# The wide matmuls read and write their columns from the last to the first

## The chip, the cores and the metric

The kernel runs on one core of a Trainium2 chip. The time is what the device takes for one execution of the whole program, in microseconds (us); lower is better. A kernel's figure is the median of several runs.

## The reference

The reference computes three transformer layers, in float32, for 256 tokens of width 2048: a mixed block (stick-breaking attention, latent attention with rotary positions, two sigmoid gates, then a feed-forward part of 5632), an attention layer with grouped keys and a gate, and a retention layer. Nearly all of its arithmetic is products of the 256 tokens with a weight matrix:

```
u = rms_norm(h, norm_pre_mix)
proj = u @ w_in
...
gu = rms_norm(h, norm_pre_ffn) @ w_gate_up
g, up = gu[..., :D_FF], gu[..., D_FF:]
h = h + rms_norm((silu(g) * up) @ w_down, norm_post_ffn)
...
proj = h @ attn_w_in_2
...
proj = x @ ret_w_in_2
...
return (o * silu(g)) @ ret_w_out_2
```

## The kernel before, in words

The weights come in 852 **units** of 128 partitions x 1024 float32 (512 KB; some are narrower), in the order of the program (`UNITS`), through four slots. For each unit SyncE loads `raw`, ScalarE rounds it to `whi` (L1012), and VectorE takes the rest, `wlo = raw - whi` (L1616; POOL does it for a few units at the joints between stages). The activations are split in the same way into a high and a low part (`xh` and `xl`, `osh` and `osl`, `yTh` and `yTl`, `latTh` and `latTl`).

TensorE then multiplies. The stationary operand is a block of 128 features x 128 tokens of the activations, the moving operand is a strip of the weights, 512 columns wide (448 for the latent projections, 384 for `w_uq`), and the product goes to one bank of PSUM with as many columns, where it accumulates. Each product is three matmuls, issued by the helper `three` (L428): high by high (L430), high by low (L431), low by high (L432). A unit holds two strips, there are two blocks of tokens, so a unit takes 2 x 2 x 3 = 12 wide matmuls. Each matmul loads its stationary operand anew (LDWEIGHTS, which the profile shows as PEld).

Four places in the program issue them:

- `unit` (L434): the products with `w_in`, `w_uq`, `w_o_sb` and `w_o_mla`, `w_gate_up`, `a_w_in` and `r_w_in`; it waits for `lo_done` once per unit and then issues the 12.
- `by_tile` and `body`, inside `rows`: the products with `w_out`, `w_down`, `a_w_out` and `r_w_out`, into all eight banks.
- `first_units`: the first four units of the feed-forward and of the attention layer, one block of tokens after the other.
- the loop for `w_ukv` (8 units, 96 matmuls), which calls `three` by itself.

`three` also serves the small products of the attention and of the retention (`sb_logits`, `mla_values` and their like, 64 to 512 columns), and the transposes are matmuls of 128 columns. The two lines that matter are these: the moving operand and the bank are plain ascending slices,

```
last = three(acc[:, pair, t, 0:width], sh[:, kt0 + k, tok], sl[:, kt0 + k, tok],
             whi[:, slot, k * width:(k + 1) * width], wlo[:, slot, k * width:(k + 1) * width],
```

Of the kernel before, what the change touches and what calls it, by code (L numbers as in the profile page):

```python
# [46 lines left out]
CW = 512  # L47
# [23 lines left out]
def repeat(eng, n, body, own=None, last=False):  # L71


    if own:
        own.enter()
    body(0)
    if own:
        own.measured()
    end = n - 1 if last else n
    if end > 1:  # L80
        with eng.Fori(1, end) as i:
            if own:
                own.at(i)
            body(i)
    if last:
        if own:
            own.at(n - 1)
        body(n - 1)
    if own:
        own.leave(n)  # L90
# [40 lines left out]
def slot_of(base, i, per):  # L131

    return base % R, base // R + i * (per // R), base + i * per


def build(nc, x, xT, positions, g_pre, w_in, b_gate, g_lat, w_uq, w_ukv, w_o_sb, w_o_mla, w_out, g_post_mix,
# [4 lines left out]
    with ExitStack() as ctx:  # L141
# [12 lines left out]
        def put(name, shape, dt):  # L154
            t = place(name, shape, dt, top[0])
            n = 4
            for s in shape[1:]:
                n *= s
            top[0] += -(-n // 32) * 32
            return t  # L160

        raw = put("raw", [P, R, UE], F32)
        whi = put("whi", [P, R, UE], F32R)
        wlo = put("wlo", [P, R, UE], F32R)
        xh = put("xh", [P, DK, TOK], F32R)
        xl = put("xl", [P, DK, TOK], F32R)
# [120 lines left out]
        acc = ctx.enter_context(nc.psum_tensor("acc", [P, 2, T, CW], F32))  # L287
        aux = ctx.enter_context(nc.psum_tensor("aux", [P, 4, CW], F32))

        banks = [acc[:, 0, 0], acc[:, 0, 1], acc[:, 1, 0], acc[:, 1, 1], aux[:, 0], aux[:, 1], aux[:, 2], aux[:, 3]]  # L290
# [4 lines left out]
        def sem(name):  # L295
            if name not in names:
                names[name] = ctx.enter_context(nc.semaphore(name))
            return names[name]
# [126 lines left out]

        @block.tensor
        def _(pe):
            def three(dst, lh, ll, rh, rl, start, stop):  # L428

                pe.matmul(dst, lh, rh, start=start, stop=False, skip_group_check=True)  # L430
                pe.matmul(dst, lh, rl, start=False, stop=False, skip_group_check=True)  # L431
                return pe.matmul(dst, ll, rh, start=False, stop=stop, skip_group_check=True)  # L432

            def unit(base, i, per, pair, kt0, restart=None, sh=xh, sl=xl, width=CW):  # L434


                slot, turn, n = slot_of(base, i, per)
                pe.wait_ge(lo_done, n + 1)
                for k in range(2):
                    for t in range(T):  # L440
                        tok = slice(t * P, (t + 1) * P)
                        last = three(acc[:, pair, t, 0:width], sh[:, kt0 + k, tok], sl[:, kt0 + k, tok],
                                     whi[:, slot, k * width:(k + 1) * width], wlo[:, slot, k * width:(k + 1) * width],
                                     start=k == 0 and kt0 in (0, restart), stop=False)
                last.then_inc(used, 1)

            def turn_blocks(src, blocks, bank0=0):
# [7 lines left out]
            def rows(name, n_kt, sh, sl, free, turned):  # L455

                def by_tile(i):


                    for t in range(T):
                        tok = slice(t * P, (t + 1) * P)
                        for half in range(2):
                            if i == 0 and t == 0:
                                free(half)
                            for c in range(2):
                                cols = slice(c * CW, (c + 1) * CW)
                                for k in range(2):
                                    slot, turn, n = slot_of(UNITS[name] + 4 * i + 2 * k + half, 0, 4)  # L470
                                    if t == 0 and c == 0:
                                        pe.wait_ge(sem(name + "_stage"), i * 2 + k + 1)
                                        pe.wait_ge(lo_done, n + 1)
                                    buf = (2 * i + k) % 4
                                    last = three(banks[4 * t + 2 * half + c], sh[:, buf, tok], sl[:, buf, tok],
                                                 whi[:, slot, cols], wlo[:, slot, cols], start=i == 0 and k == 0, stop=False)
                                    if t == 1 and c == 1 and k == 0:
                                        last.then_inc(used, half + 1)
                                if (t, half, c) == (1, 1, 1):
                                    last.then_inc(used, 1)  # L480
                                elif i:
                                    last.then_inc(sem("bank_done"), 1)
                        if i == 0 and t == 0:
                            turned()

                def body(i):

                    for k in range(4):
                        pe.wait_ge(sem(name + "_stage"), i * 4 + k + 3)
                        for half in range(2):  # L490
                            slot, turn, n = slot_of(UNITS[name] + 4 + 2 * k + half, i, 8)
                            pe.wait_ge(lo_done, n + 1)
                            for c in range(2):
                                for t in range(T):
                                    tok = slice(t * P, (t + 1) * P)
                                    cols = slice(c * CW, (c + 1) * CW)
                                    buf = (k + 2) % 4
                                    last = three(banks[4 * t + 2 * half + c], sh[:, buf, tok], sl[:, buf, tok],
                                                 whi[:, slot, cols], wlo[:, slot, cols], start=False, stop=False)
                            last.then_inc(used, 1)  # L500
                by_tile(0)
                repeat(pe, (n_kt - 4) // 4, body)
                by_tile(n_kt // 2 - 1)

            def turned(name, c):

                pe.wait_ge(sem(name + "_evA"), c + 1)
                pe.wait_ge(sem(name + "_evD"), c + 1)  # L510
                at_least(pe, sem(name + "_cpA"), c)
                at_least(pe, sem(name + "_cpD"), c)
# [37 lines left out]
            for c in range(2):  # L550
                pe.wait_ge(sem("qkv_evA"), 7 + c - 1)
                pe.wait_ge(sem("qkv_evD"), 7 + c - 1)
                for u in range(8):
# [7 lines left out]
                    if c == 0 and u == 6:  # L561
# [3 lines left out]
                        for t in range(T):  # L565
                            last = pe.transpose(aux[:, 1, t * P:(t + 1) * P], krot[:, t], ident[:])
# [36 lines left out]
            for c in range(4):  # L603
# [6 lines left out]
                for u in range(2):  # L610
                    slot, turn, n = slot_of(UNITS["ukv"] + 2 * c + u, 0, 4)
                    pe.wait_ge(lo_done, n + 1)
                    for k in range(2):
                        for t in range(T):
                            tok = slice(t * P, (t + 1) * P)
                            last = three(acc[:, c % 2, t], latTh[:, 6 + 2 * u + k, tok], latTl[:, 6 + 2 * u + k, tok],
                                         whi[:, slot, k * CW:(k + 1) * CW], wlo[:, slot, k * CW:(k + 1) * CW],
                                         start=u == 0 and k == 0, stop=False)
# [148 lines left out]
            def first_units(name, phase, done):  # L767

                turn_tile(0, done, name)
                for t in range(T):  # L770
                    if t == 1:
                        turn_tile(1, done, name)
                    tok = slice(t * P, (t + 1) * P)
                    for u in range(4):
                        slot, turn, n = slot_of(UNITS[phase] + u, 0, 4)
                        if t == 0:
                            pe.wait_ge(lo_done, n + 1)
                        if u % 2 == 0:
                            pe.wait_ge(sem(name + "_xlo"), 4 * t + u // 2 + 1)
                        for k in range(2):  # L780
                            last = three(acc[:, 0, t], xh[:, 2 * u + k, tok], xl[:, 2 * u + k, tok],
                                         whi[:, slot, k * CW:(k + 1) * CW], wlo[:, slot, k * CW:(k + 1) * CW],
                                         start=u == 0 and k == 0, stop=False)
                        if t == 1:
                            last.then_inc(used, 1)


            def up_turn(j):
# [3 lines left out]
                turn_blocks(s0, 4).then_inc(sem("up_tr"), 1)  # L792

            first_units("ffn", "up", "mixer_done")

            def up(i):
# [17 lines left out]


            first_units("a", "aqkv", "ffn_done")

            def a_turn(c):
# [99 lines left out]
            def ag_turned():  # L918
# [3 lines left out]
                pe.wait_ge(sem("ag_cpD"), 4)  # L922
            rows("aout", DK, osh3, osl3, ag_free, ag_turned)
            first_units("r", "ret", "attn_done")


# [1512 lines left out]
```

## Time and profile before

| | us |
|---|---|
| median of 3 runs | 2578.68 (2576.73 to 2579.38) |
| the profiled execution, its own time | 2576.4 |
| its span, first to last instruction | 2574.1 |

| engine | busy, us | share of the span |
|---|---|---|
| PE (matmul) | 2508.1 | 97% |
| PEld (weight load) | 2089.1 | 81% |
| DVE (VectorE) | 1531.4 | 59% |
| ACT (ScalarE) | 1224.2 | 48% |
| POOL (GpSimd) | 57.1 | 2% |

The 2.3 us between the profiled execution's time and its span lie before the first and after the last instruction. A row of the timeline gives the start of an instruction, its duration, engine, line, operation, the tiles it writes and reads, and its shape. Matmuls are pipelined: the next starts before the one before it has ended, so the distance between two starts tells how fast TensorE takes them, and the duration of one does not. The granted clock is a share of TensorE's full speed: 1.00 is 2.4 GHz, 0.50 is 1.2 GHz.

### The profile page before, as it was taken

To read this page: it belongs to the slowest core of one execution; us is meant where nothing else is said; L and a number is where in the kernel's file an instruction comes from. 1 tells how busy PE (TensorE), PEld (TensorE's weight loads), DVE (VectorE), ACT (ScalarE), POOL (GpSimd) and SP (SyncE) were. 2 spreads that over 40 slices of the span, in tenths; PEclk is the share of its full clock that TensorE was granted. 3 is DMA by queue.
4 is the path that set the end of the run, shared out by engine and by line. 5 is a ranking of instruction groups with operands and counts; after the bars stand their busy time and mean duration, and the time that the engine had idled before them with its cause. 6 is when DMAs were issued, how large, how long until landed. Compare 5 with 4: busy or idle time off the path is not lost.

```text
span 2574.1 us, 33845 instructions
## 1 busy us (share of the span) xinstructions
PE 2508.1 (97%) x11598; PEld 2089.1 (81%) x11598; DVE 1531.4 (59%) x2119; ACT 1224.2 (48%) x1543; POOL 57.1 (2%) x50
## 2 busy tenths in 40 slices
PE   8999999999999999999999999998999999999997
PEld 6888888787788888887888788887788888888885
DVE  5557656565744444445555787656756566666456
ACT  5455775534544444444444445553444444444442
POOL 0000000000100000000000100001000000000001
PEclk9999999999999999999999999999999999999998
DMA  8666555675566666665665554455556555555663
GB/s 269 174 187 187 174 178 174 234 240 184 158 206 187 188 189 188 192 188 181 194 191 176 177 187 142 131 174 162 178 173 185 177 180 179 172 179 171 216 192 123
DMA packets 215301, 472.19 MB, mean 183 GB/s; under 512 B 14688, under 2 KB 26016, under 8 KB 213920
## 3 DMA queue, kind: packets, MB, share of 16 engines
q1 hardware_dynamic: 205248, 445.70, 56.9%
q10 hardware_dynamic: 7904, 14.68, 1.6%
q0 software_dynamic: 2048, 10.53, 1.1%
q8 instruction: 55, 0.90, 0.1%
q14 instruction: 46, 0.38, 0.0%
HBM read 464.57 MB, written 6.29 MB: 183 GB/s over the span
## 4 chain that ended last, share of the span: by engine, by line
PE 91%; DVE 4%; ACT 2%; issue 2%; DMA 1%; ACTq 0%; DVEq 0%; SPq 0%; POOLq 0%
PE acc L430 25%; PE acc L432 25%; PE acc L431 25%; PE aux L430 5%; PE aux L432 5%; PE aux L431 5%; PE aux L451 1%; ACT whi L1012 1%; DMA raw<-w_o_sb 1%; DMA xT_raw<-xT 0%; DVE stats L2227 0%; DVE h L2217 0%; DVE wlo L1616 0%; DVE h L2239 0%; DVE rs_t L1667 0%
## 5 line engine op out<-in xcount | busy, mean ns | idle before, releaser
L1616 DVE TENSOR_TENSOR wlo<-raw,whi 128x1024 fp32r<-128x1024 f32 x840 | 1022.4, 1224 | 934.4 <-ACT whi L1012 930.6
L1012 ACT ACTIVATE whi<-raw 128x1024 fp32r<-128x1024 f32 x852 | 900.7, 1060 | 1181.7 <-PE acc L432 840.8
L430 PE MATMUL acc<-whi,xh 128*128 128x512 f32 (+1 forms) x2336 | 921.3, 394 | 15.8 <-DVE xl L1676 11.3
L432 PE MATMUL acc<-whi,xl 128*128 128x512 f32 (+1 forms) x2336 | 912.1, 390 | 0.0
L431 PE MATMUL acc<-wlo,xh 128*128 128x512 f32 (+1 forms) x2336 | 911.8, 390 | 0.0
L430 PEld LDWEIGHTS acc<-whi,xh 128*128 128x128 f32 x2336 | 441.8, 189 | 105.5 <-DVE xl L1676 11.7
L432 PEld LDWEIGHTS acc<-whi,xl 128*128 128x128 f32 x2336 | 441.2, 189 | 91.1
L431 PEld LDWEIGHTS acc<-wlo,xh 128*128 128x128 f32 x2336 | 442.1, 189 | 86.6
L430 PE MATMUL aux<-whi,osh 128*128 128x512 f32 x432 | 168.4, 390 | 3.5 <-DVE agT L2160 0.9
L430 PE MATMUL acc<-whi,osh 128*128 128x512 f32 x432 | 168.8, 391 | 2.1 <-DVE s L2041 0.7
L432 PE MATMUL acc<-whi,osl 128*128 128x512 f32 x432 | 168.2, 389 | 0.0
L432 PE MATMUL aux<-whi,osl 128*128 128x512 f32 x432 | 168.1, 389 | 0.0
L431 PE MATMUL acc<-wlo,osh 128*128 128x512 f32 x432 | 168.1, 389 | 0.0
L431 PE MATMUL aux<-wlo,osh 128*128 128x512 f32 x432 | 168.1, 389 | 0.0
L430 PEld LDWEIGHTS acc<-whi,osh 128*128 128x128 f32 x432 | 81.1, 188 | 21.1 <-issue 2.5
L430 PEld LDWEIGHTS aux<-whi,osh 128*128 128x128 f32 x432 | 81.1, 188 | 20.9 <-ACT mixT L1298 1.1
L432 PEld LDWEIGHTS aux<-whi,osl 128*128 128x128 f32 x432 | 81.1, 188 | 17.1
L432 PEld LDWEIGHTS acc<-whi,osl 128*128 128x128 f32 x432 | 81.1, 188 | 17.1
L431 PEld LDWEIGHTS aux<-wlo,osh 128*128 128x128 f32 x432 | 81.1, 188 | 16.7
L431 PEld LDWEIGHTS acc<-wlo,osh 128*128 128x128 f32 x432 | 81.1, 188 | 16.6
L430 PE MATMUL acc<-whi,yTh 128*128 128x512 f32 x128 | 50.9, 398 | 2.5 <-DVE s L1951 2.5
L396 POOL TENSOR_TENSOR wlo<-raw,whi 128x1024 fp32r<-128x1024 f32 x12 | 30.8, 2586 | 992.9 <-ACT whi L1012 992.8
(375 smaller groups left out, 1796.2 us busy)
## 6 DMA issues: line engine op xcount, KB each, us to landing
raw<-r_w_in SPq DMA_DIRECT2D x192, 512.0 KB, 3.7
raw<-w_gate_up SPq DMA_DIRECT2D x176, 512.0 KB, 3.6
raw<-w_in SPq DMA_DIRECT2D x112, 512.0 KB, 3.7
raw<-w_down SPq DMA_DIRECT2D x88, 512.0 KB, 4.2
raw<-a_w_in SPq DMA_DIRECT2D x80, 512.0 KB, 3.7
raw<-r_w_out SPq DMA_DIRECT2D x64, 512.0 KB, 4.4
raw<-w_out SPq DMA_DIRECT2D x32, 512.0 KB, 4.5
raw<-a_w_out SPq DMA_DIRECT2D x32, 512.0 KB, 4.6
```

The costliest lines, as they stand in the source:

```text
L396: nc.gpsimd.tensor_tensor(wlo[:, slot], raw[:, slot], whi[:, slot].bitcast(F32), ALU.subtract).then_inc(lo_done, 1)
L430: pe.matmul(dst, lh, rh, start=start, stop=False, skip_group_check=True)
L431: pe.matmul(dst, lh, rl, start=False, stop=False, skip_group_check=True)
L432: return pe.matmul(dst, ll, rh, start=False, stop=stop, skip_group_check=True)
L451: last = pe.transpose(aux[:, bank0 + b // 2, (b % 2) * TOK + t * P:(b % 2) * TOK + (t + 1) * P], src[:, t, b * P:(b + 1) * P], ident[:])
L1012: A(whi[:, slot], raw[:, slot], ACT.Copy).then_inc(hi_done, 1)
L1616: V.tensor_tensor(wlo[:, slot], raw[:, slot], f32(whi[:, slot]), ALU.subtract).then_inc(lo_done, 1)
```

## The change

A new helper `wide` does what `three` does, on views of the bank and of the two weight strips whose columns run backwards. `unit`, `by_tile`, `body` and `first_units` call it in place of `three`; the stationary operand is read as before. The loop for `w_ukv`, the small products and the transposes keep `three`, and stay ascending.

```
+            def wide(dst, lh, ll, rh, rl, start):
+
+                dst, rh, rl = dst[:, ::-1], rh[:, ::-1], rl[:, ::-1]
+                pe.matmul(dst, lh, rh, start=start, stop=False, skip_group_check=True)
+                pe.matmul(dst, lh, rl, start=False, stop=False, skip_group_check=True)
+                return pe.matmul(dst, ll, rh, start=False, stop=False, skip_group_check=True)
+
...
-                        last = three(acc[:, pair, t, 0:width], sh[:, kt0 + k, tok], sl[:, kt0 + k, tok],
-                                     whi[:, slot, k * width:(k + 1) * width], wlo[:, slot, k * width:(k + 1) * width],
-                                     start=k == 0 and kt0 in (0, restart), stop=False)
+                        last = wide(acc[:, pair, t, 0:width], sh[:, kt0 + k, tok], sl[:, kt0 + k, tok],
+                                    whi[:, slot, k * width:(k + 1) * width], wlo[:, slot, k * width:(k + 1) * width],
+                                    start=k == 0 and kt0 in (0, restart))
...
-                                    last = three(banks[4 * t + 2 * half + c], sh[:, buf, tok], sl[:, buf, tok],
-                                                 whi[:, slot, cols], wlo[:, slot, cols], start=i == 0 and k == 0, stop=False)
+                                    last = wide(banks[4 * t + 2 * half + c], sh[:, buf, tok], sl[:, buf, tok],
+                                                whi[:, slot, cols], wlo[:, slot, cols], start=i == 0 and k == 0)
```

`body` and `first_units` change in the same way. The number of instructions, their order on every engine and every wait are the same; in the program as built the first wide matmul reads `whi` with a step of -1 from element 511 (before: +1 from element 0) and writes its bank with a step of -1 from the bank's element 511. Column c of the strip still goes to column c of the bank, and for each column the products are added in the same order.

## Rows read from the trace of the kernel before

**Rows 1.** Page: the span, and each engine's busy time, share and instructions.
```profile
span 2574.1 us, 33845 instructions
...
PE 2508.1 (97%) x11598; PEld 2089.1 (81%) x11598; DVE 1531.4 (59%) x2119; ACT 1224.2 (48%) x1543; POOL 57.1 (2%) x50
```
**Rows 2.** Page: the chain of work that ended last, by engine, then by line.
```profile
PE 91%; DVE 4%; ACT 2%; issue 2%; DMA 1%; ACTq 0%; DVEq 0%; SPq 0%; POOLq 0%
PE acc L430 25%; PE acc L432 25%; PE acc L431 25%; PE aux L430 5%; PE aux L432 5%; PE aux L431 5%; PE aux L451 1%; ACT whi L1012 1%; DMA raw<-w_o_sb 1%; DMA xT_raw<-xT 0%; DVE stats L2227 0%; DVE h L2217 0%; DVE wlo L1616 0%; DVE h L2239 0%; DVE rs_t L1667 0%
```
**Rows 3.** Timeline, PE, 512 columns, full clock: start us, duration us, what.
```profile
1000.00 0.39 PE L432 MATMUL acc<-whi,xl 128*128 128x512 f32 x1
1000.23 0.39 PE L430 MATMUL acc<-whi,xh 128*128 128x512 f32 x1
...
1002.72 0.39 PE L432 MATMUL acc<-whi,xl 128*128 128x512 f32 x1
```
**Rows 4.** Timeline, PE, 448 columns, latent projections.
```profile
127.91 0.36 PE L430 MATMUL acc<-whi,xh 128*128 128x448 f32 x1
...
130.95 0.36 PE L430 MATMUL acc<-whi,xh 128*128 128x448 f32 x1
```
**Rows 5.** Timeline, PE, 384 columns, product with w_uq.
```profile
211.82 0.33 PE L432 MATMUL acc<-whi,latTl 128*128 128x384 f32 x1
...
212.86 0.33 PE L432 MATMUL acc<-whi,latTl 128*128 128x384 f32 x1
```
**Rows 6.** Timeline, PE, 256 columns, retention scores.
```profile
2306.22 0.28 PE L430 MATMUL aux<-rqh 128*128 128x256 f32 x1
...
2307.18 0.28 PE L432 MATMUL aux<-rqh,rql 128*128 128x256 f32 x1
```
**Rows 7.** Timeline, PE, 512 columns, in the half-clock stretch of rows 8.
```profile
1801.77 0.63 PE L431 MATMUL acc<-wlo,xh 128*128 128x512 f32 x1
...
1805.61 0.63 PE L431 MATMUL acc<-wlo,xh 128*128 128x512 f32 x1
```
**Rows 8.** Windows: stretch, its length, engines' busy us, granted clock (PEclk), DMA share, GB/s.
```profile
1000.00:1003.00 3.00, 3.00 (x15) 2.49 (x14) 1.23 (x1) 1.34 (x2) 0.00 (x0) 1.00 0.57 177
...
1793.00:1805.00 12.00, 7.47 (x25) 6.36 (x26) 11.86 (x23) 3.95 (x6) 4.82 (x3) 0.50 0.38 114
```
**Rows 9.** Groups by form, PE: the wide matmuls (count, busy us, mean ns, idle before).
```profile
L430 PE MATMUL acc<-whi,xh 128*128 128x512 f32 x2240 | 886.1, 396 | 15.8 <-DVE xl L1676 11.3 <-DVE xl L1984 2.2 <-DVE xl L1979 2.1
...
L430 PE MATMUL acc<-whi,osh 128*128 128x512 f32 x432 | 168.8, 391 | 2.1 <-DVE s L2041 0.7 <-DVE s L1956 0.5 <-issue 0.4
L430 PE MATMUL aux<-whi,osh 128*128 128x512 f32 x432 | 168.4, 390 | 3.5 <-DVE agT L2160 0.9 <-DVE rgT L2320 0.9 <-DVE mixT L1937 0.9
...
L430 PE MATMUL acc<-whi,yTh 128*128 128x512 f32 x128 | 50.9, 398 | 2.5 <-DVE s L1951 2.5
...
L430 PE MATMUL acc<-whi,xh 128*128 128x448 f32 x96 | 35.2, 366 | 0.0
...
L430 PE MATMUL acc<-whi,latTh 128*128 128x384 f32 x48 | 16.2, 338 | 0.0
```
**Rows 10.** Page: the weights' two splits, on DVE and ACT.
```profile
L1616 DVE TENSOR_TENSOR wlo<-raw,whi 128x1024 fp32r<-128x1024 f32 x840 | 1022.4, 1224 | 934.4 <-ACT whi L1012 930.6
L1012 ACT ACTIVATE whi<-raw 128x1024 fp32r<-128x1024 f32 x852 | 900.7, 1060 | 1181.7 <-PE acc L432 840.8
```
**Rows 11.** Page: GB/s that the DMA engines moved, in 40 equal slices of the span.
```profile
GB/s 269 174 187 187 174 178 174 234 240 184 158 206 187 188 189 188 192 188 181 194 191 176 177 187 142 131 174 162 178 173 185 177 180 179 172 179 171 216 192 123
```

More of the change, by code:

```diff
@@ L497, in body @@
                                     buf = (k + 2) % 4
-                                    last = three(banks[4 * t + 2 * half + c], sh[:, buf, tok], sl[:, buf, tok],
-                                                 whi[:, slot, cols], wlo[:, slot, cols], start=False, stop=False)
+                                    last = wide(banks[4 * t + 2 * half + c], sh[:, buf, tok], sl[:, buf, tok],
+                                                whi[:, slot, cols], wlo[:, slot, cols], start=False)
                             last.then_inc(used, 1)
@@ L780, in first_units @@
                         for k in range(2):
-                            last = three(acc[:, 0, t], xh[:, 2 * u + k, tok], xl[:, 2 * u + k, tok],
-                                         whi[:, slot, k * CW:(k + 1) * CW], wlo[:, slot, k * CW:(k + 1) * CW],
-                                         start=u == 0 and k == 0, stop=False)
+                            last = wide(acc[:, 0, t], xh[:, 2 * u + k, tok], xl[:, 2 * u + k, tok],
+                                        whi[:, slot, k * CW:(k + 1) * CW], wlo[:, slot, k * CW:(k + 1) * CW],
+                                        start=u == 0 and k == 0)
                         if t == 1:
```

## The prediction

> **What bounds the kernel now.** I read the page's shares first, then the chain, and then the timeline, since the busy time of a matmul does not say how fast TensorE takes them. The page has PE busy for 97% of the span, no other engine over 59% but PE's own weight loads [rows 1]. The chain that ended last runs through PE for 91% of the span, through DVE, ACT, DMA and issue for the other 9%, and the lines on it are the three of `three` [rows 2]. So what a wide matmul costs goes to the end one for one. What it costs is the distance between starts. At full clock 12 matmuls of 512 columns start in 2.72 us, **226.7 ns** each, while the row of each gives 0.39 us [rows 3]; of 448 columns 15 start in 3.04 us, 202.7 ns [rows 4]; of 384 columns 6 in 1.04 us, 173.3 ns [rows 5]; of 256 columns 8 in 0.96 us, 120 ns [rows 6].
>
> From 256 to 512 columns that is 106.7 ns for 256 columns, or 0.417 ns for one, which is a column per cycle of 2.4 GHz. 512 columns at that rate are 213.3 ns, so each matmul carries **13.3 ns** beside its columns (16.0 at 448, 13.3 at 384 and 256). In a stretch with a granted clock of 0.50 [rows 8] 9 matmuls of 512 columns start in 3.84 us, 426.7 ns each [rows 7]: exactly 512 cycles of 1.2 GHz, and the 13.3 ns are gone. The reader is to see two things: at full clock the array takes a column per cycle, so nothing that feeds it or takes its results may fall under that rate; and a fixed gap at every switch from one matmul to the next shows only there.
>
> **The change part by part.** Nothing is moved: instructions, order and waits are the same on each engine. So no wait gets another cover, and everything hangs on one unknown, what a wide matmul costs when its moving operand and its bank are walked with a step of -1. The trace of before has no descending operand, so the cost must be bounded.
>
> How many there are: the groups hold 2240 + 432 + 432 + 128 = 3232 products of 512 columns, 96 of 448 and 48 of 384 [rows 9], each of three matmuls (the groups of L431 and L432 have the same counts): 9696, 288 and 144 matmuls, **10,128** in all. At the distances above they take 9696 x 226.7 + 288 x 202.7 + 144 x 173.3 ns = 2198.1 + 58.4 + 25.0 = 2281.5 us of the 2574.1. The 96 for `w_ukv`, the small products and the transposes don't change.
>
> *From below:* the most that a backward walk could give back is the fixed gap. If it went: 9696 x 13.3 + 288 x 16.0 + 144 x 13.3 ns = 129.0 + 4.6 + 1.9 = 135.5 us less. The columns can't be taken faster than one per cycle.
>
> *From above:* the nearest row for a stream that runs at half the rate is the half-clock one, 426.7 ns for 512 columns [rows 7]; with 373.4 for 448 and 320.0 for 384 by the same proportion, it is 9696 x 200.0 + 288 x 170.7 + 144 x 146.7 ns = 1939.2 + 49.2 + 21.1 = 2009.5 us more.
>
> *The value I take: zero.* Each column is still one element from each partition and one to each, neighbours in memory follow each other as before, only mirrored; the first read starts at element 511 in place of 0. The same distance to a tenth of a ns per column at three widths that start at different places in a slot [rows 3 to 6] says that the rate does not hang on where a strip begins. The sum is 0, against the profiled execution's own 2576.4 us, which is 2.3 us under the median of the runs shown. I forecast that median's neighbourhood, **2578 us**. A measurement of this kernel tells about 0.2% from no change, 5.2 us, or 0.51 ns for each of the 10,128 matmuls: a very small price per matmul would already show.
>
> What lies beside PE hides nothing here and asks nothing: ACT's split takes 1060 ns and DVE's 1224 ns [rows 10] of the 12 x 226.7 = 2720 ns that PE needs for a unit, and they write slots of `whi` and `wlo` that PE is not reading. If PE went faster they would still have room.
>
> A page of the Trainium skill speaks against the change: "Advanced Engine Details and Errata", section PSUM Cachelines, gives PSUM lines of two float32 values and says that any non-contiguous access pattern slows matmuls significantly. It does not say whether a step of -1 counts as contiguous; if it doesn't, the first rival below is what it would make of this kernel. No row here shows a PSUM operand with another step than +1.
>
> **The rivals.**
>
> *The descending stream runs at half rate (slower).* At full clock the columns already come at exactly one per cycle with nothing to spare [rows 3, 6]. If whatever pairs neighbouring columns on the way in or out does so only for ascending ones, each column would take two cycles, and a matmul of 512 would have the 426.7 ns of the half-clock rows, though the granted clock stays at 1.00. Place: every wide matmul in `unit` and `rows`. Price: 2009.5 us, time 2576.4 + 2009.5 = **4586 us**. It decides as soon as a column takes over one cycle: 1% of the rate is 2.1 ns per matmul, 22 us. For it: the lack of slack. Against it: mirrored neighbours still share whatever line they lie in. Chance 0.18.
>
> *The switch gets dearer (slower).* The fixed gap depends on the start of the next stream; a start at the far end could lengthen it, say to twice: 135.5 us more, **2712 us**. From 0.51 ns on it shows. For it: the gap exists, and shows only at full clock. Against it: it is the same 13.3 ns at 256, 384 and 512 columns. Chance 0.12.
>
> *The gap shrinks (faster).* The gap is 13.3 ns at full clock and nothing at half clock [rows 3, 7], so it is some start-up with a time of its own that a slower array hides; if it belongs to how a stream of operands begins, the other direction could avoid it. All of it gone gives 2576.4 - 135.5 = **2441 us**. Nothing else would then stop it: a unit of 512 KB in 12 x 213.3 = 2560 ns is 205 GB/s, and the first slice moved 269 [rows 11]; DVE would be at 1531 of 2441 us. For it: there is something to win at every matmul. Against it: no row connects the gap with a direction. Chance 0.28.
>
> The Trainium skill, "TensorE: Matmul & The Clock Gate", in Part 1 on the gap between matmuls, states a floor of about 2.5 ns per matmul, hidden at the lower clock. By that figure the gap here could fall by some 10.8 ns, an estimate of 10,128 x 10.8 = 109 us less, near 2467 us. That the gap is hidden at half clock the trace shows too (426.7 ns); its size differs (13.3 ns).
>
> *The change doesn't do what it says.* Both sides could be folded back to ascending, being reversed alike. The program as built keeps the step of -1, so only the hardware could do that. The time would be that of no change, and the case is counted there.
>
> **How the numbers follow.** No change 0.42, the gap shrinks 0.28, half rate 0.18, the dearer switch 0.12. That gives faster by over 0.2% 0.28, within 0.2% 0.42, slower 0.30. The likeliest is no change, 2578 us; its own range is 2573 to 2584. The range for 8 in 10 leaves out half rate and takes the others with the ends worked out: 2441 to 2712 us. It is wide because the bounds of one unknown price, paid ten thousand times, make it so.
>
> **What would show it.** In the profile after, the distance between starts in the middle of a long stage decides at once: 226 to 227 ns at 512 columns and full clock is my forecast; about 213 to 216 is the gap gone; about 427 at granted clock 1.00 is half rate; anything between 227.5 and 300 with the per-column slope of 448 and 384 columns unchanged is a dearer switch. The small products must keep their distance (120 ns at 256 columns), as must the `w_ukv` matmuls (about 227). ACT's and DVE's splits should keep 1060 and 1224 ns; if those grow, the walk collides with them in SBUF and my claim that nothing beside PE is touched is wrong. The prediction is wrong if the distance moves by over half a nanosecond.

## The result, and the profile after

The change made the kernel slower: 2633.86 us (median of 4 runs, 2632.61 to 2635.71) against 2578.23 us for the kernel before (median of 4 runs), a ratio of **1.0219** with a 95% interval of 1.0207 to 1.0232, or 55.6 us. The prediction was 2578 us and no change; the time lies inside the range of 2441 to 2712 us, on the side to which I had given 0.30. All ratios here are of undisturbed runs: of the ten of the kernel that only writes backwards (below), two were slow, at 3599 and 8965 us, and count in no ratio.

The page of the kernel after, the lines that answer to [rows 1, 2, 10]: span, engines, chain by line, and the two splits.

```profile
span 2631.6 us, 33845 instructions
...
PE 2565.4 (97%) x11598; PEld 2091.1 (79%) x11598; DVE 1532.8 (58%) x2119; ACT 1223.9 (47%) x1543; POOL 57.0 (2%) x50
...
PE acc L431 25%; PE acc L432 25%; PE acc L433 25%; PE aux L431 4%; PE aux L432 4%; PE aux L433 4%; PE aux L458 1%; PE aux L437 1%; PE aux L438 1%; PE aux L439 1%; ACT whi L1019 1%; DMA raw<-w_o_sb 0%; DVE stats L2234 0%; DMA xT_raw<-xT 0%; DVE h L2224 0%
...
L1623 DVE TENSOR_TENSOR wlo<-raw,whi 128x1024 fp32r<-128x1024 f32 x840 | 1023.1, 1224 | 991.2 <-ACT whi L1019 987.6
L1019 ACT ACTIVATE whi<-raw 128x1024 fp32r<-128x1024 f32 x852 | 900.5, 1059 | 1241.2 <-PE acc L433 872.8
```

PE is busy 57.3 us longer (2508.1 before), DVE, ACT and POOL do the same work in the same time, and the splits still take 1224 and 1059 ns. The chain is PE's own matmuls as before (`wide` is L431 to L433, `three` now L437 to L439). Only the other engines' idle time grew: ACT's before its split by 59.5 us, 32.0 of them put down to PE.

The timeline of the kernel after, PE alone, first and last row of an unbroken run of matmuls: 19 of 448 columns, 16 of 384, 11 of 512 in a stretch at half clock, 37 of 512 at full clock, and 12 of 256 (which `three` still issues, ascending).

```profile
128.64 0.37 PE L431 MATMUL acc<-whi,xh 128*128 128x448 f32 x1
...
132.36 0.37 PE L431 MATMUL acc<-whi,xh 128*128 128x448 f32 x1
...
214.30 0.34 PE L431 MATMUL acc<-whi,latTh 128*128 128x384 f32 x1
...
216.96 0.34 PE L431 MATMUL acc<-whi,latTh 128*128 128x384 f32 x1
...
690.86 0.63 PE L432 MATMUL acc<-wlo,xh 128*128 128x512 f32 x1
...
695.12 0.63 PE L433 MATMUL acc<-whi,xl 128*128 128x512 f32 x1
...
984.81 0.40 PE L431 MATMUL acc<-whi,xh 128*128 128x512 f32 x1
...
993.21 0.40 PE L431 MATMUL acc<-whi,xh 128*128 128x512 f32 x1
...
2361.16 0.28 PE L437 MATMUL aux<-rqh 128*128 128x256 f32 x1
...
2362.47 0.28 PE L439 MATMUL aux<-rqh,rql 128*128 128x256 f32 x1
```

| columns | before, ns | after, ns |
|---|---|---|
| 512, full clock | 226.7 [rows 3] | 8.40 us / 36 = **233.3** |
| 448 | 202.7 [rows 4] | 3.72 / 18 = 206.7 |
| 384 | 173.3 [rows 5] | 2.66 / 15 = 177.3 |
| 256, still ascending | 120 [rows 6] | 1.31 / 11 = 119.1 |
| 512, half clock | 426.7 [rows 7] | 4.26 / 10 = 426 |

So what a matmul takes beside its columns, the gap, grew from 13.3 to 20.0 ns at 512 columns (213.3 ns of columns), by 4.0 ns at the two narrower widths, not at all for the products that stayed ascending, and at half clock there is still none. The matmuls for `w_ukv`, 512 columns wide and still ascending, are a control within the same kernel: their 92 distances under 300 ns have a mean of 228.4 ns before and after.

With the counts of the prediction the growth is 9696 x 6.6 + 288 x 4.0 + 144 x 4.0 ns = 64.0 + 1.2 + 0.6 = 65.8 us. The spans differ by 57.5. Pairing the starts of both traces one by one, most of the missing 8.3 us has two sources. The profiled execution after has 35 wide distances of 426 or 427 ns, the half clock, and the one before has 57 (mean granted clock 0.992 and 0.990); the pairs with such a distance in either trace give back 4.1 us. And the 721 distances that stood at 229 to 236 ns before, and stayed under 300, grew by only 1.3 ns each, 5.3 less than the 6.6 (3.8 us).

Writes of the other engines are not what the descending matmuls pay for: in the stretch of the 37 matmuls at full clock DVE is busy for 4.28 of 8.40 us and ACT for 3.67, and each of the 36 distances is 233 or 234 ns, whether one of them runs beside it or not.

### The profile page after: what moved, and what is told of

Same layout as the page of the kernel before. It is cut to its first block, busy times and chain, and to the rows that moved or that the text cites. A ratio compares the mean times of both kernels' runs of the same rounds, so it can differ in the third digit from the quotient of the medians.

```text
span 2631.6 us, 33845 instructions
## 1 busy us (share of the span) xinstructions
PE 2565.4 (97%) x11598; PEld 2091.1 (79%) x11598; DVE 1532.8 (58%) x2119; ACT 1223.9 (47%) x1543; POOL 57.0 (2%) x50
## 4 chain that ended last, share of the span: by engine, by line
PE 92%; DVE 4%; issue 1%; ACT 1%; DMA 1%; ACTq 0%; DVEq 0%; SPq 0%; POOLq 0%
PE acc L431 25%; PE acc L432 25%; PE acc L433 25%; PE aux L431 4%; PE aux L432 4%; PE aux L433 4%; PE aux L458 1%; PE aux L437 1%; PE aux L438 1%; PE aux L439 1%; ACT whi L1019 1%; DMA raw<-w_o_sb 0%; DVE stats L2234 0%; DMA xT_raw<-xT 0%; DVE h L2224 0%
## 5 line engine op out<-in xcount | busy, mean ns | idle before, releaser
L1623 DVE TENSOR_TENSOR wlo<-raw,whi 128x1024 fp32r<-128x1024 f32 x840 | 1023.1, 1224 | 991.2 <-ACT whi L1019 987.6
L1019 ACT ACTIVATE whi<-raw 128x1024 fp32r<-128x1024 f32 x852 | 900.5, 1059 | 1241.2 <-PE acc L433 872.8
L431 PE MATMUL acc<-whi,xh 128*128 128x512 f32 (+1 forms) x2336 | 937.4, 401 | 16.7 <-DVE xl L1683 11.4
L432 PE MATMUL acc<-wlo,xh 128*128 128x512 f32 (+1 forms) x2336 | 929.1, 398 | 0.0
L433 PE MATMUL acc<-whi,xl 128*128 128x512 f32 (+1 forms) x2336 | 928.3, 397 | 0.0
L431 PEld LDWEIGHTS acc<-whi,xh 128*128 128x128 f32 x2336 | 441.6, 189 | 118.6 <-DVE xl L1683 11.8
L433 PEld LDWEIGHTS acc<-whi,xl 128*128 128x128 f32 x2336 | 441.3, 189 | 104.1
L432 PEld LDWEIGHTS acc<-wlo,xh 128*128 128x128 f32 x2336 | 441.9, 189 | 98.7
L431 PE MATMUL aux<-whi,osh 128*128 128x512 f32 x432 | 172.0, 398 | 3.5 <-DVE agT L2167 0.9
L431 PE MATMUL acc<-whi,osh 128*128 128x512 f32 x432 | 172.3, 399 | 2.0 <-DVE s L2048 0.7
L433 PE MATMUL aux<-whi,osl 128*128 128x512 f32 x432 | 171.7, 397 | 0.0
L433 PE MATMUL acc<-whi,osl 128*128 128x512 f32 x432 | 171.7, 397 | 0.0
L432 PE MATMUL acc<-wlo,osh 128*128 128x512 f32 x432 | 171.7, 397 | 0.0
L432 PE MATMUL aux<-wlo,osh 128*128 128x512 f32 x432 | 171.7, 397 | 0.0
L431 PEld LDWEIGHTS acc<-whi,osh 128*128 128x128 f32 x432 | 81.2, 188 | 23.6 <-issue 2.3
L431 PEld LDWEIGHTS aux<-whi,osh 128*128 128x128 f32 x432 | 81.2, 188 | 23.6 <-ACT mixT L1305 1.1
L433 PEld LDWEIGHTS acc<-whi,osl 128*128 128x128 f32 x432 | 81.2, 188 | 19.7
L433 PEld LDWEIGHTS aux<-whi,osl 128*128 128x128 f32 x432 | 81.2, 188 | 19.7
L432 PEld LDWEIGHTS aux<-wlo,osh 128*128 128x128 f32 x432 | 81.2, 188 | 19.5
L432 PEld LDWEIGHTS acc<-wlo,osh 128*128 128x128 f32 x432 | 81.2, 188 | 19.3
L431 PE MATMUL acc<-whi,yTh 128*128 128x512 f32 x128 | 51.3, 400 | 1.6 <-DVE s L1958 1.6
```

The costliest lines, as they stand in the source:

```text
L433: return pe.matmul(dst, ll, rh, start=False, stop=False, skip_group_check=True)
L1019: A(whi[:, slot], raw[:, slot], ACT.Copy).then_inc(hi_done, 1)
L1623: V.tensor_tensor(wlo[:, slot], raw[:, slot], f32(whi[:, slot]), ALU.subtract).then_inc(lo_done, 1)
```

## The experiments

Two questions stood open: which side of the change costs, the read or the write, and what the gap is made of. Unless said otherwise the edits are to `wide`, and all its four callers keep it. The distance between starts is read from an unbroken run of 37 matmuls of 512 columns as above, in the same stretch (985 to 993 us).

### Read or write

```
-                dst, rh, rl = dst[:, ::-1], rh[:, ::-1], rl[:, ::-1]
+                rh, rl = rh[:, ::-1], rl[:, ::-1]      (read_only)
+                dst = dst[:, ::-1]                     (write_only)
```

> The wide matmuls read their weight strips from the last column to the first but write the bank in ascending order, so that each strip's columns land mirrored. Theory R (the price of 6.7 ns per wide matmul comes from the descending read of the moving operand): distance between starts at 512 columns 233 ns, time about 2634 us. Theory W (it comes from the descending write of PSUM): 226.7 ns, about 2578 us. Theory M (it comes from both, each in part): between, with the remainder in the kernel that only writes backwards.

> The wide matmuls read ascending and write the bank from the last column to the first, so that each strip's columns land mirrored. Theory R: 226.7 ns between starts at 512 columns, about 2578 us. Theory W: 233 ns, about 2634 us. Theory M: what the kernel that only reads backwards leaves.

Timeline of the kernel that only reads backwards:

```profile
984.73 0.40 PE L432 MATMUL acc<-wlo,xh 128*128 128x512 f32 x1
...
993.13 0.40 PE L432 MATMUL acc<-wlo,xh 128*128 128x512 f32 x1
```

and of the one that only writes backwards:

```profile
984.68 0.39 PE L432 MATMUL acc<-wlo,xh 128*128 128x512 f32 x1
...
992.84 0.39 PE L432 MATMUL acc<-wlo,xh 128*128 128x512 f32 x1
```

Reading backwards alone: 233.3 ns, 2631.41 us, ratio 1.0208 (1.0187 to 1.0230), the whole price. Writing backwards alone: 226.7 ns, 2578.47 us (median of all ten runs), ratio 1.0000 (0.9990 to 1.0011), nothing. Theory R holds, W and M are out: the direction in which PSUM is written costs nothing here at 512 columns, and nothing at 384 either (174.8 ns on average in both kernels).

At 448 columns the two sides can't be told apart. The kernel that only writes backwards takes 206.0 ns there on average, most of its distances 206 or 207, where the kernel before has 202.7. But the ascending units of the first scan below (order 0), which leave the write as it was, also stand at 206 and 207 in two of their three rounds: at this width an ascending read has two patterns, and which one it falls into isn't explained. So the 4.0 ns at 448 columns, 1.2 of the 65.8 us, are not shown to be the price of the read.

### Each matmul, or the boundary between two

```
-                dst, rh, rl = dst[:, ::-1], rh[:, ::-1], rl[:, ::-1]
+                back, rl = dst[:, ::-1], rl[:, ::-1]
...
-                pe.matmul(dst, lh, rl, start=False, stop=False, skip_group_check=True)
+                pe.matmul(back, lh, rl, start=False, stop=False, skip_group_check=True)
```

> Only the second of the three matmuls of a product (high by low) runs backwards, in operand and bank. If each descending matmul pays for itself, whatever stands beside it: one start distance of three at 233 ns, the other two at 226.7, about 2578 + 56/3 = 2597 us. If the price lies in the boundary between two matmuls (where one stream ends and the next begins), the two boundaries of the turned matmul differ from all others: both change, for instance 2 of 3 dearer (about 2615 us) or both cheaper (under 2578 us).

```profile
984.79 0.39 PE L431 MATMUL acc<-whi,xh 128*128 128x512 f32 x1
985.01 0.40 PE L432 MATMUL acc<-wlo,xh 128*128 128x512 f32 x1
985.25 0.39 PE L433 MATMUL acc<-whi,xl 128*128 128x512 f32 x1
985.47 0.39 PE L431 MATMUL acc<-whi,xh 128*128 128x512 f32 x1
...
993.03 0.39 PE L431 MATMUL acc<-whi,xh 128*128 128x512 f32 x1
```

This timeline gives 8.24 us / 36 = 228.9 ns: 2.2 ns over before, a third of 6.6. The time is 2593.5 us, ratio 1.0059 (1.0038 to 1.0080), 15.2 us where a third of 55.6 is 18.5. Only the distance that follows the start of the descending matmul (L432) is longer: before rounding, the first three here are 227, 233 and 227 ns. Each descending matmul pays for itself; that its neighbours run the other way is no matter.

### The order within a pair, or the direction of the stream

```
+                def turned(a):
+                    return a.rearrange("p (a b) -> p a b", b=2)[:, ::-1, :]
-                dst, rh, rl = dst[:, ::-1], rh[:, ::-1], rl[:, ::-1]
+                dst, rh, rl = turned(dst), turned(rh), turned(rl)
```

with b=2 for pairs, and b=64 for blocks of 64 columns.

> Operand and bank run backwards in pairs of columns, ascending within a pair (510, 511, 508, 509, ...). If the price comes from the order within a pair of columns that share 8 bytes, or from a start at an odd element: 226.7 ns, about 2578 us. If it comes from the direction in which the stream as a whole moves: 233 ns, about 2634 us. If a second dimension in the pattern or broken contiguity has a price of its own, over 233 ns and over 2634 us.

> Operand and bank ascend within blocks of 64 columns, and the blocks follow each other from the last to the first. If what counts is how the moving read walks past the weight load from line to line: ascending for 256 bytes at a time it should behave like the kernel before, near 226.7 ns and 2577 us, plus at most a little at each of the 8 jumps. If the price belongs to starting at the far end of the strip: 233.4 ns and 2632 us.

Pairs: 233.3 ns in the same stretch, 2634.35 us, ratio 1.0220 (1.0199 to 1.0240), the full price. So it isn't the order of two columns that lie side by side, nor an odd first element. Blocks of 64 columns, timeline:

```profile
984.72 0.39 PE L433 MATMUL acc<-whi,xh 128*128 128x512 f32 x1
...
992.88 0.39 PE L433 MATMUL acc<-whi,xh 128*128 128x512 f32 x1
```

226.7 ns, and 2579.21 us in its one run, beside 2575.01 for the kernel before; over the whole trace the wide distances of 512 columns under 300 ns have a mean of 227.4 ns in both kernels. A stream that starts at the far end and jumps back seven times, but ascends for 256 bytes at a time, costs no more than a plain ascending one. So it isn't where the read begins. Blocks of 16 columns, in the second scan below, pay the full price: what counts is how the read moves over a stretch longer than 64 bytes and at most 256 (blocks of 32 columns were not run).

### Does the weight load beside it matter?

While a wide matmul streams, the weight load of the next one reads its 128 columns of the activations. Four kernels change only how that load walks, for an ascending and for a descending moving read; the output rows become products with other tokens. Step 0 is an edit to `wide`; step 2 is one to `unit`, `by_tile` and `body`, so `first_units` keeps its load. Each kernel ran once (the kernel before beside them: 2577.28 us).

```
+                lh, ll = lh[:, 0:1].broadcast_to([lh.shape[0], P]), ll[:, 0:1].broadcast_to([ll.shape[0], P])   (step 0)
...
-                        tok = slice(t * P, (t + 1) * P)
+                        tok = slice(t, None, 2)        (step 2)
...
+                rh, rl = rh[:, ::-1], rl[:, ::-1]      (the two with the read backwards)
```

> Moving operand and bank ascending as before; the weight load of each wide matmul reads the same element 128 times (step 0 over the tokens; all 128 output rows become the product with one token). Theory S (the gap at the switch belongs to the moving stream alone): 226.7 ns between starts at 512 columns as before, about 2577 us. Theory C (the gap is made of collisions in SBUF between the moving read and the weight load that runs beside it, so it depends on how the two walk relative to each other): a distance other than 226.7 ns, anywhere from 213.3 (2441 us) up.

> As the run with a weight load of step 0, and the moving operand read backwards (the bank ascending: columns land mirrored). Theory S (the descending moving read pays by itself): 233.4 ns, about 2631 us. Theory C (only the walk relative to the weight load counts): against a load that stands still both directions are alike, so the same distance as in the run with step 0 and ascending columns, within 1 ns.

> Moving operand and bank ascending as before; the weight load takes every second token (even, then odd tokens, in place of the first and the second 128; the output rows are permuted), so it walks 8 bytes per element and 1 KB in all, except in the first units of two layers. Theory S: 226.7 ns at 512 columns, about 2577 us. Theory C: another distance, since the load walks twice as fast.

> As the run with a weight load of every second token, and the moving operand read backwards (columns land mirrored). Theory S: 233.4 ns, about 2631 us. Theory C: another distance than 233.4, and another difference between the two directions than 6.7 ns.

Timeline with step 0, ascending, in two stretches:

```profile
984.79 0.39 PE L432 MATMUL acc<-wlo,xh 128*128 128x512 f32 x1
...
993.03 0.39 PE L432 MATMUL acc<-wlo,xh 128*128 128x512 f32 x1
...
2019.65 0.39 PE L433 MATMUL acc<-whi,xl 128*128 128x512 f32 x1
...
2027.99 0.39 PE L433 MATMUL acc<-whi,xl 128*128 128x512 f32 x1
```

with step 0, descending:

```profile
984.77 0.40 PE L432 MATMUL acc<-whi,xh 128*128 128x512 f32 x1
...
993.17 0.40 PE L432 MATMUL acc<-whi,xh 128*128 128x512 f32 x1
```

and with step 2, ascending:

```profile
984.71 0.39 PE L430 MATMUL acc<-whi,xh 128*128 128x512 f32 x1
...
993.11 0.39 PE L430 MATMUL acc<-whi,xh 128*128 128x512 f32 x1
```

| weight load | moving read ascending | descending |
|---|---|---|
| every token (step 1) | 226.7 ns, 2578 us | 233.3 ns, 2634 us |
| one token 128 times (step 0) | 228.9 and 231.7 ns, 2607.44 us | 233.3 ns, 2631.59 us |
| every second token (step 2) | 233.3 ns, 2625.7 us | 233.3 ns, 2633.38 us |

Theory S fails in the middle column: with nothing changed but the weight load, the ascending matmul goes from 226.7 to 233.3 ns. Its gap is not the moving stream's own. But Theory C's sentence for a load that stands still, that both directions be alike, fails too: 228.9 to 231.7 against 233.3. In this stretch the descending read stays at 233.3 under all three loads; over the whole traces its means at 512 columns lie between 233.5 and 233.8. It isn't wholly indifferent to the load, though: with step 0 its mean goes from 206.9 to 204.5 ns at 448 columns.

Is it only that the load takes longer? The weight loads of the first matmul of a product, from the page of the kernel before and from that of step 2, ascending:

```profile
L430 PEld LDWEIGHTS acc<-whi,xh 128*128 128x128 f32 x2336 | 441.8, 189 | 105.5 <-DVE xl L1676 11.7
...
L430 PEld LDWEIGHTS acc<-whi,xh 128*128 128x128 f32 x2336 | 453.4, 194 | 103.9 <-DVE xl L1682 9.9
```

It takes 189 ns before, 194 with step 2, 189 with step 0, and in the trace it starts 2 to 4 ns after the matmul beside it. So it is over more than 30 ns ahead of the next start in each of them, and its length doesn't set the distance.

### Does its place matter?

```
-        xh = put("xh", [P, DK, TOK], F32R)
-        xl = put("xl", [P, DK, TOK], F32R)
+        xh = put("xh", [P, DK, TOK + 4], F32R)[:, :, 0:TOK]
+        xl = put("xl", [P, DK, TOK + 4], F32R)[:, :, 0:TOK]
```

> The kernel before, with each block of xh and xl moved 16 bytes further than the one ahead of it (rows of 260 elements, 256 used), so that the 16 blocks of a product start at 0, 16, ... 240 bytes against the weight strips; osh, osl, yT and lat keep their places. If the gap comes from collisions of the weight load with the moving read that depend on where the two stand relative to each other: distances of the matmuls with xh and xl that vary from block to block around 226.7 ns, those with osh at 226.7 as before. If only how fast and which way they walk counts, not where they start: 226.7 ns at every block, about 2577 us.

> The change itself with the same 16-byte skew of xh and xl. If the place counts: distances around 233.4 ns that vary from block to block. If it doesn't: 233.4 ns everywhere, about 2632 us.

Timeline of the ascending kernel with the skew: the first matmul of blocks 8 and 9, then of 15, 0 and 1 of a product (six matmuls to a block).

```profile
1836.66 0.40 PE L430 MATMUL acc<-whi,xh 128*128 128x512 f32 x1
...
1838.06 0.39 PE L430 MATMUL acc<-whi,xh 128*128 128x512 f32 x1
...
1846.41 0.39 PE L430 MATMUL acc<-whi,xh 128*128 128x512 f32 x1
...
1847.77 0.39 PE L430 MATMUL acc<-whi,xh 128*128 128x512 f32 x1
...
1849.13 0.39 PE L430 MATMUL acc<-whi,xh 128*128 128x512 f32 x1
```

Block 8, 128 bytes off: 1.40 us / 6 = 233.3 ns. Blocks 15 and 0, at 240 and 0 bytes: 1.36 / 6 = 226.7 ns. In the retention's products blocks 2 to 14 have means of 229.8 to 233.5, while the matmuls with `osh` and `osl`, which were not moved, kept 226.8. The kernel took 2603.65 us (before: 2575.01; one run each, here and for the one below). With the read backwards, 2634.84 us, the blocks lie between 233.3 and 236.1 ns. So for the ascending read the place of the activations against the weight strips decides as much as the direction: 128 bytes off, an ascending matmul costs what a descending one does; the descending read moves by at most 2.8 ns with the place. And the kernel before stands at the best of the 16 places: 227.0 ns on average at 0 bytes, 227.4 at 240, 227.9 at 16, and more at all others.

### Other walks, and one that is faster

If the gap depends on how the two reads walk, other orders of the same columns may shrink it. In two scans each unit takes its columns in an order chosen by its place in the product (b columns at a time, from h parts of the strip in turn, the outer sweep ascending or descending, in the second scan the inner one too); operand and bank alike.

```
+                    a = a.rearrange("p (h a b) -> p a h b", h=parts, b=b)
+                    return a[:, ::-1] if back else a
```

> The kernel before, with the moving operand and the bank of each unit walked in one of eight orders, by the unit's place in its product (the products in rows keep the ascending order): 0 ascending; lines of 4 columns taken in turn from 2 parts of the strip, 1 ascending and 2 descending; from 4 parts, 3 ascending and 4 descending; 5 lines of 4 columns descending; 6 as 2 with 8 columns at a time; 7 from 8 parts, descending. Theory C (collisions with the weight load beside it, by place and relative walk): the distances at 512 columns differ from order to order, 0 stays at 226.7 ns, 5 is at 233.4 as in pairs; an order that never meets the load's line would come down toward 213.3. Theory F (whatever the order, the gap does not fall under 13.3 ns, and only a descending walk adds 6.7): 226.7 for 0, 1 and 3, 233.4 for 2, 4, 5, 6 and 7.

> As the first scan of orders, with others, by the unit's place in its product. At 512 columns: 0 blocks of 16 columns from the last to the first; 1, 2, 3 lines of 4 columns that jump by 128, 64 and 32 bytes; 4 as 2 with 8 columns at a time; 5 as 2, its sweeps descending; 6 as 3, each sweep descending; 7 blocks of 8 columns from the last to the first. At 448 and 384 columns other walks over 4 parts. Theory C (the gap comes from where the moving read and the weight load stand to each other from line to line): the first scan's 193 ns at 448 columns (6 ns over its columns) is an order that rarely meets the load, so some order at 512 may fall under 226.7 ns, to 220 or so; walks that jump by 128 bytes are dear (over 240), and blocks of 16 columns stand between ascending and descending. Theory F (ascending is the best there is at 512 columns): none under 226.7.

Timeline of the first scan, the first matmuls of the units of orders 4, 5, 6, 7 and 0 at 512 columns (12 matmuls to a unit):

```profile
1935.37 0.44 PE L441 MATMUL acc<-whi,xh 128*128 128x512 f32 x1
...
1938.59 0.41 PE L441 MATMUL acc<-whi,xh 128*128 128x512 f32 x1
...
1941.40 0.41 PE L441 MATMUL acc<-whi,xh 128*128 128x512 f32 x1
...
1944.40 0.45 PE L441 MATMUL acc<-whi,xh 128*128 128x512 f32 x1
...
1947.76 0.40 PE L441 MATMUL acc<-whi,xh 128*128 128x512 f32 x1
```

3.22, 2.81, 3.00 and 3.36 us for 12: 268, 234, 250 and 280 ns. Order 5, lines from the last to the first, costs what pairs cost. Orders 4, 6 and 7 take their lines in turn from parts that lie 512, 1024 and 256 bytes apart, and cost 23 to 53 ns more than ascending; the whole scan took 2752.12 us in its one run (before: 2573.86). It is not their direction: over the retention's products orders 1 and 3, which take parts 1024 and 512 bytes apart and ascend, have means of 251 and 267 ns, their descending twins 2 and 4 of 248 and 269. That alone puts Theory F out, which gave 226.7 to orders 1 and 3. But at 448 columns order 4 (parts 448 bytes apart) has its 12 matmuls in this timeline, first and last:

```profile
144.12 0.36 PE L441 MATMUL acc<-whi,xh 128*128 128x448 f32 x1
...
146.27 0.35 PE L443 MATMUL acc<-whi,xl 128*128 128x448 f32 x1
```

2.15 us / 11 = 195 ns, under the 202.7 of the ascending order. The second scan, timeline of the units of orders 7, 0, 1 and 2 and of the unit after them:

```profile
1846.90 0.40 PE L441 MATMUL acc<-whi,xh 128*128 128x512 f32 x1
...
1849.70 0.40 PE L441 MATMUL acc<-whi,xh 128*128 128x512 f32 x1
...
1852.50 0.41 PE L441 MATMUL acc<-whi,xh 128*128 128x512 f32 x1
...
1855.44 0.39 PE L441 MATMUL acc<-whi,xh 128*128 128x512 f32 x1
...
1858.13 0.39 PE L441 MATMUL acc<-whi,xh 128*128 128x512 f32 x1
```

Blocks of 8 and of 16 columns backwards: 233.3 ns both. Lines that jump by 128 bytes: 245. Lines that jump by 64 bytes, in four ascending sweeps: 2.69 / 12 = **224.2 ns**, under the kernel before. The orders that the timeline doesn't show have means over the retention's products of 233 (3, jumps of 32 bytes), 233 (4), 228 (5) and 237 ns (6). The scan as a whole took 2609.08 us, one run too. Theory F, ascending the best there is, is out at 512 columns too. So this order went into every wide matmul:

```
+                def jump(a):
+                    return a.rearrange("p (h a b) -> p a h b", a=4, b=4)
+                dst, rh, rl = jump(dst), jump(rh), jump(rl)
```

> Every wide matmul (the same 10,128 as in the change) takes its columns in lines of 4, each 64 bytes after the one before, in 4 ascending sweeps over the strip (columns 0 to 3, 16 to 19, 32 to 35, ... then 4 to 7, 20 to 23, ...), in operand and bank alike. In the second scan this order stood at 218 to 230 ns, its steady run of four 218, 230, 224, 221, mean 223.3. Theory C: 223.3 at 512 columns throughout, 9696 x 3.4 ns = 33 us less, about 2545 us, faster than both kernels. If the order only gained as a neighbour of other orders in the scan, or 448 and 384 columns pay more: 2560 to 2580 us.

> The same walk, with each block of xh and xl 16 bytes further than the one ahead of it. Theory C: distances with xh and xl that vary from block to block, some of them perhaps under 223 ns, which would name a better place for the activations; those with osh as in the run without the skew. If the place of the weight load doesn't matter for this walk: the same at every block, about 2545 us.

Two unbroken runs of the first kernel's timeline (37 matmuls, and 72):

```profile
1249.76 0.39 PE L433 MATMUL acc<-whi,osh 128*128 128x512 f32 x1
...
1257.92 0.40 PE L433 MATMUL acc<-whi,osh 128*128 128x512 f32 x1
...
1809.08 0.38 PE L433 MATMUL acc<-whi,xh 128*128 128x512 f32 x1
...
1824.93 0.38 PE L435 MATMUL acc<-whi,xl 128*128 128x512 f32 x1
```

**It beats both kernels:** 2563.02 us (median of 6 runs), ratio to the kernel before 0.9942 (0.9930 to 0.9955), 14.5 us less. It is under half of the 33 us expected: 15.85 us / 71 = 223.2 ns in the second stretch, as in the scan, but 8.16 / 36 = 226.7 in the first. The distances repeat in one of two patterns (218, 230, 224, 221, mean 223.3, or 220, 222, 221, 234, 239, 225, 226, 220, mean 225.9), and which of them a stretch falls into changes mostly after waits. The dearer one holds for most of the kernel, some 7,300 of 9,700 distances against some 1,500 in the cheaper: over the whole trace the wide distances of 512 columns under 300 ns have a mean of 226.3 ns (227.4 before), those of 448 columns 194.5 (202.7 before). So the time lies in the expectation's second range; of its two reasons the first fits (226.3 alone, 224.2 among other orders), the second doesn't, since 448 columns got cheaper. With the skew the time is 2561.64 us, one run; the blocks differ (222.1 to 229.8 ns), and no place is clearly better for the whole.

## Why the prediction was wrong

- *What bounds the kernel* was right: PE's distance between starts goes to the end, 65.8 us by the rows, 57.5 in the span.
- *The fixed gap* was read rightly as the thing that could change: 13.3 ns beside the columns at full clock, none at half clock; 20.0 ns now, still none at half clock. But its growth is not fixed: 6.6 ns at 512 columns, 4.0 at 384. The rows give starts alone, so whether the time is lost at the switch or while the columns stream is not shown.
- *The value I took, zero, is the step that failed.* The price of the step of -1 is 6.6 ns for each matmul of 512 columns (226.7 to 233.3), all of it for the read (233.3 ns in the kernel that only reads backwards). My first reason, that neighbours follow each other as before, only mirrored, took a mirrored read for an equal one: pairs and blocks of 8 or 16 columns backwards pay in full, blocks of 64 that ascend don't. My second, equal distances at three widths "that start at different places in a slot", says nothing of direction. Where the stream begins is indeed no matter (blocks of 64 begin at the far end), but all those starts lie at multiples of 256 bytes in a slot, and with the activations moved against the strips by steps of 16 bytes the ascending distance goes up to 233.5. From samples at one alignment I concluded for all.
- *"They write slots of `whi` and `wlo` that PE is not reading"* covered ACT and DVE, rightly, but not TensorE's own second read, the weight load. Its place and walk change the gap of an ascending matmul (step 0, step 2, skew). The prediction never priced it, although PEld stood in [rows 1] with 81%. That the load is also what the descending read pays for is not shown: no load and no place tried took a stretch of it under 233.3 at 512 columns, and only the mean of 204.5 in place of 206.9 at 448 (step 0) speaks for it.
- "TensorE: Matmul & The Clock Gate" of the Trainium skill, Part 2, in step 1 of "Step-by-step: what each phase is for", says that loading the next weights takes no read bandwidth from the running matmul. The runs with step 2 and with the skew, 226.7 to 233 ns, show that for these operands the load's walk and place do cost the running matmul time.
- *The rival "the switch gets dearer"*, 0.12, came nearest: every wide matmul, only at full clock, with 6.6 ns in place of the 13.3 I used, so 55.6 us in place of 135.5. Its mechanism, a start at the far end, is out: blocks of 64 columns start there and take 226.7 ns. That the time lies in my range is luck in part, since "say to twice" was a guess and not read from a row.
- *Half rate* did not come: 233.3, not 426.7.
- The Trainium skill's rule on PSUM lines, "Advanced Engine Details and Errata", section PSUM Cachelines, would have spoken for half rate if a step of -1 counted as non-contiguous. Writing PSUM so left the time at a ratio of 1.0000 (0.9990 to 1.0011), and the fastest kernel here writes its banks in lines of four columns that jump by 64 bytes.
- *The gap shrinks* was wrong for this change and right in kind: 224.2 and 195 ns show that the order of the read can shrink it, but by another walk.

Shown: it is the read, and each descending matmul pays for itself; for an ascending read the gap depends on place and walk of the weight load beside it, and with the kernel's own load on the walk of the moving read over tens of bytes (with a load of every second token both directions take 233.3 ns). Open: why. That the two reads collide somewhere in SBUF is a reading that fits (parts 256, 512 and 1024 bytes apart are the dear ones, the gap depends on place in steps of 16 bytes, and it is gone when the array takes columns at half the rate), but no run counts collisions, and none does without a weight load beside the matmul, which would tell what each read pays alone. Why the descending read stays at 233.3 ns at 512 columns under three different loads isn't explained, nor in which direction the load itself walks.

## What to carry to other kernels

Where matmuls run back to back at full clock, the gap is worth reading from the distance between starts: 13 ns on 227 is 6% of this kernel, and it moved between 8 and 67 ns with nothing but the order and the place of the reads. In this kernel PSUM could be written from either end at no cost to the whole (ratio 1.0000). What paid was a moving operand that ascends for at least 256 bytes at a time, and activations that lie within 16 bytes of the place against the weight strips that they have in the kernel before; both are to be measured anew for other operands. A walk in 16-byte lines 64 bytes apart gained 0.6% here, and a scan that gives each unit its own order prices eight walks in one run. It prices them among their neighbours, though: the 33 us that this scan promised came to 14.5.

## What the runs showed of the hardware that I had not expected

- At full clock, the place and walk of the weight load change what the ascending matmul beside it takes: moving only the activations by 128 bytes takes a matmul of 512 columns from 226.7 to 233.3 ns.
- A bank of PSUM of 512 columns written from its last column to its first costs nothing: 226.7 ns, ratio 1.0000.
- Lines taken in turn from parts 256 bytes apart make a matmul of 512 columns take 280 ns, 53 more than ascending, at full clock.
